# Two-layer hybrid encoder: first constants reordered, gate products between layer 0's last sums and division, score groups in bunches of two and one

## What was changed

- The constants: the iota and the six vector operations for layer 0's distances come before those for layer 1's. TensorE and ScalarE wait only for the vector of ones, the epsilon and the sink, GpSimd for nothing, and ScalarE's fill of layer 0's tables waits for the distances itself. In the first sequence this fill (16 exponentials) stands behind the first norm.
- Layer 0's attention: a pair of heads has its score groups issued as two and then one, instead of each one step ahead. The sums of the pair before stand behind the scores of the single group.
- Behind the last scores, one gate and up product stands before the last sums and one between them and the last division. The norm of block 1 ahead of the feed-forward network is begun in the stream and ended beside the output projection of block 3.
- The first gates of layer 0 leave out block 0, since those products have been done, and go block by block.
- Layer 1: 5 of the 32 output products planned among the last head pair's scores are left over, and all left over come behind the last division.
- A projection or a gate product waits for the pieces of A one by one, instead of for all eight.

```diff
@@ -321,7 +321,7 @@
                 yield from self.piece(other)
         yield from self.rest(other)
 
-    def stream0(self, si, norm2):
+    def stream0(self, si, norm2, norm21):
 
         yield from self.around(self.q0(si, 1), norm2)
         yield from self.around(itertools.chain(self.kv0(si, 2), self.q0(si, 2)), self.norm(0, si, 3, "pool", 6, 2))
@@ -329,56 +329,61 @@
         yield from self.release(4)
         yield from self.q0(si, 3)
         yield from self.out0(si, 0)
-        yield from self.around(itertools.chain(self.out0(si, 1), self.out0(si, 2)),
-                               self.norm(2, si, 0, "pool", 6, 2), self.norm(2, si, 1, "pool", 6, 2))
+        yield from self.around(itertools.chain(self.out0(si, 1), self.out0(si, 2)), self.norm(2, si, 0, "pool", 6, 2),
+                               self.some(norm21, 5))
 
     def attention0(self, si, stream, tiles):
-        groups = [(B, c, g) for B in range(4) for c in range(8) for g in range(3)]
-        done = 0
-        yield ("s0", (si,) + groups[0], 0)
-        for i, (B, c, g) in enumerate(groups):
-            if i + 1 < len(groups):
-                yield ("s0", (si,) + groups[i + 1], (i + 1) % 2)
-            if i >= 3 and g == 1:
-                before = groups[i - g - 1]
+        scored, done, before = 0, 0, None
+        for B, c, some in [(B, c, some) for B in range(4) for c in range(8) for some in ((0, 1), (2,))]:
+            for k, g in enumerate(some):
+                yield ("s0", (si, B, c, g), (scored + k) % 2)
+            if some == (2,) and before is not None:
                 for k in range(3):
-                    yield ("pv0", (si, before[0], before[1], k), self.pt - 4 + k)
-            yield ("e0", (si, B, c, g), i % 2, self.pt)
-            yield ("m0", (si, B, c, g), self.pt)
-            self.pt += 1
-            if i >= 3:
-                before = groups[i - g - 1]
-                if g == 2:
-                    yield ("ln0", (si, before[0], before[1]))
-                    yield ("divide0", (si, before[0], before[1]))
+                    yield ("pv0", (si,) + before + (k,), self.pt - 5 + k)
+            for g in some:
+                yield ("e0", (si, B, c, g), scored % 2, self.pt)
+                yield ("m0", (si, B, c, g), self.pt)
+                scored += 1
+                self.pt += 1
+            if some == (2,):
+                if before is not None:
+                    yield ("ln0", (si,) + before)
+                    yield ("divide0", (si,) + before)
+                before = (B, c)
             yield from self.taken_out()
-            while done < tiles * (i + 1) // 92:
+            while done < min(tiles, tiles * (scored + (some == (0, 1)) * -0.5) // 92):
                 yield from self.product(stream)
                 done += 1
         yield from self.taken_out()
         yield from self.rest(stream)
+
+        self.use_banks([6, 7, 0, 1, 2, 3, 4, 5])
+        yield from self.product(self.gate(0, si, 0, 0, 0, 8))
         for k in range(3):
             yield ("pv0", (si, 3, 7, k), self.pt - 3 + k)
+        yield from self.product(self.gate(0, si, 1, 1, 0, 10))
         yield ("ln0", (si, 3, 7))
         yield ("divide0", (si, 3, 7))
+        yield from self.taken_out()
 
     def layer0(self, si):
         self.use_banks(range(8))
         self.base0 = self.take(("ka", 0))
-        yield ("fill0", si)
         norm2 = self.norm(0, si, 2, "pool", 6, 2)
         if si == 0:
             yield from self.rest(self.norm(0, si, 0, "act", 0))
+            yield ("fill0", si)
             yield from self.rest(self.around(self.kv0(si, 0), self.norm(0, si, 1, "act", 2)))
             yield from self.rest(self.q0(si, 0))
         else:
+            yield ("fill0", si)
             yield from self.rest(self.around(itertools.chain(self.kv0(si, 0), self.q0(si, 0)),
                                              self.final(si - 1, 3, "act", 3), self.norm(0, si, 1, "act", 3)))
         yield from self.rest(self.around(self.kv0(si, 1), self.some(norm2, 4)))
         self.use_banks([6, 7])
-        yield from self.attention0(si, self.stream0(si, norm2), 56)
-        self.use_banks(range(8))
-        yield from self.rest(self.around(self.out0(si, 3), self.norm(2, si, 2, "act", 3)))
+        norm21 = self.norm(2, si, 1, "pool", 6, 2)
+        yield from self.attention0(si, self.stream0(si, norm2, norm21), 56)
+        yield from self.rest(self.around(self.around(self.out0(si, 3), norm21), self.norm(2, si, 2, "act", 4)))
 
     def some(self, gen, n):
 
@@ -401,8 +406,8 @@
         loads = iter(range(f1 - f0))
         if part == 0:
 
-            for k in range(2):
-                for tb in range(3):
+            for tb in range(1 - l, 3):
+                for k in range(2):
                     yield from self.gate(l, si, k, k, tb, 2 * k)
             for k in range(2):
                 yield from self.gate(l, si, k, k, 3, 0)
@@ -417,7 +422,7 @@
 
     def ffn(self, l, si):
         self.use_banks(range(8))
-        yield from self.rest(self.around(self.gates(l, si, 0), self.norm(2 + l, si, 3, "act", 3)))
+        yield from self.rest(self.around(self.gates(l, si, 0), self.norm(2 + l, si, 3, "act", 2)))
         yield from self.rest(self.downs(l, si, 0, 0, 4))
         yield from self.rest(self.gates(l, si, 1))
         yield from self.rest(self.downs(l, si, 1, 0, 1))
@@ -478,7 +483,7 @@
             if slot == 0 and some == (0, 1):
 
                 yield from self.rest(filler)
-                filler, pieces, done, at = (self.projections(si, j + 1), 36, 0, 0) if j < 7 else (final, 32, 0, 0)
+                filler, pieces, done, at = (self.projections(si, j + 1), 36, 0, 0) if j < 7 else (final, 27, 0, 0)
             for k, gi in enumerate(some):
                 yield ("s1", (si, j, slot, gi), (scored + k) % 2)
             if before is not None:
@@ -503,10 +508,11 @@
             while done < min(pieces, pieces * at // 18):
                 yield from self.piece(filler)
                 done += 1
-        yield from self.rest(filler)
         yield from self.sums1(si, *before)
         yield ("ln1", (si, 7, 3))
         yield ("divide1", (si, 7, 3))
+
+        yield from self.rest(filler)
 
     def sums1(self, si, j, slot, some, first):
         for k, gi in enumerate(some):
@@ -645,6 +651,7 @@
         io_d1 = SCR[:, 0:2304].bitcast(I32)
         io_d0 = SCR[:, 2304:3072].bitcast(I32)
         f_a, f_b, f_c = (SCR[:, o:o + 2304].bitcast(F32) for o in (3072, 5376, 7680))
+        nc.gpsimd.iota(io_d0, pattern=[[-1, 384]], base=128, channel_multiplier=1).then_inc(*self.s_iota.up("d0"))
         for kind in range(2):
 
             for h in range(2):
@@ -662,7 +669,6 @@
             nc.gpsimd.iota(view[:, :, 64 - first:64], pattern=[[-1, 4], [-4, first]], base=64,
                            channel_multiplier=1).then_inc(*self.s_iota.up("d1"))
         nc.gpsimd.iota(io_d1[:, 1024:1152], pattern=[[-1, 128]], base=0, channel_multiplier=1).then_inc(*self.s_iota.up("d1"))
-        nc.gpsimd.iota(io_d0, pattern=[[-1, 384]], base=128, channel_multiplier=1).then_inc(*self.s_iota.up("d0"))
         act.wait_ge(self.s_const, "const")
         nc.scalar.activation(out=self.ESINK[:], in_=self.ESINK[:], func=AF.Exp).then_inc(*self.s_act.up("sink"))
         step = 0
@@ -677,9 +683,10 @@
 
         nc.vector.memset(self.ONES[:], 1.0).then_inc(*up())
         nc.vector.memset(self.EPST[:], EPS).then_inc(*up())
-        dve.wait_ge(self.s_iota, "d0")
-        for io, n, thr, dst in ((io_d1, 1152, 64, self.D1[:]), (io_d0, 384, 128, self.D0[:])):
+        self.s_dve.after["ones"] = self.s_dve.count
+        for io, n, thr, dst in ((io_d0, 384, 128, self.D0[:]), (io_d1, 1152, 64, self.D1[:])):
             own()
+            dve.wait_ge(self.s_iota, "d0" if n == 384 else "d1")
             nc.vector.tensor_scalar(out=f_a[:, 0:n], in0=io, scalar1=1.0, scalar2=None, op0=ALU.mult).then_inc(*up())
             nc.vector.tensor_scalar(out=f_b[:, 0:n], in0=io, scalar1=-1.0, scalar2=None, op0=ALU.mult).then_inc(*up())
             own()
@@ -693,11 +700,10 @@
             nc.vector.scalar_tensor_tensor(out=dst, in0=f_b[:, 0:n], scalar=-BIG, in1=f_c[:, 0:n],
                                            op0=ALU.mult, op1=ALU.add).then_inc(*up())
         self.s_dve.after["const"] = self.s_dve.count
-        for q in (self.pe, self.act, self.dve):
-            q.wait_ge(self.s_dve, "const")
-            q.wait_ge(self.s_act, "sink")
+        self.pe.wait_ge(self.s_dve, "ones")
+        act.wait_ge(self.s_dve, "ones")
+        act.wait_ge(self.s_act, "sink")
         dve.wait_ge(self.s_const, "const")
-        self.pool.wait_ge(self.s_dve, "const")
 
 
 
@@ -782,8 +788,8 @@
                 pe.wait_ge(self.s_slot[n % NSLOT], ("unit", n))
                 self.slot_done[n % NSLOT] = (kind if kind != "gate" else "up", step[1])
 
-        def hidden(tb):
-            pe.wait_ge(self.s_dve, self.A_ready[tb])
+        def hidden(tb, kc=7):
```

(6 more changed lines are left out.)

## The program it belongs to

```python
for i in range(2):
    h = rmsnorm(x, norm_mix[i])
    x = x + (window_gqa_sink(h, w_qkv_a[0], w_out_a[0], sink_a[0]) if i == 0
             else dilated_mixture_attention(h, w_qkv_b[0], w_out_b[0]))
    h = rmsnorm(x, norm_ffn[i])
    x = x + (silu(h @ w_gate[i]) * (h @ w_up[i])) @ w_down[i]
return rmsnorm(x, norm_final)

# layer 0, 16 query heads of 64, 4 key heads, |t - s| <= 128:
p   = exp(q . k / 8 - slope[head] * |t - s|)
den = sum_s p
o   = (p @ v) / (den + exp(sink[head]))        # the same as softmax times the sigmoid of the reference
# layer 1: three groups (window, dilation) = (128, 1), (512, 4), (2048, 16),
# merged with softmax weights over their denominators
```

## Baseline

| | |
|---|---|
| time, median of 2 runs | 3923.56 us (3923.44 to 3923.67) |
| the profiled execution's own time | 3921.48 us |
| its span on the slowest core | 3920.4 us (cores: 3916.7 to 3920.4) |
| TensorE (PE) busy | 3772.0 us, 96% |
| VectorE (DVE) busy | 1515.0 us, 39% |
| ScalarE (ACT) busy | 1254.9 us, 32% |
| GpSimd (POOL) busy | 326.9 us, 8% |
| mean granted TensorE clock, per core | 0.989 to 0.992 |
| chain that ended last | PE 86%, ACT 6%, DVE 5%, issue 3% |

### Its profile

The page is one execution under the profiler, slowest core; times in us unless marked ns, Lnnn a source line. Parts: engine busy times, 40 slices in busy tenths (PEclk is TensorE's granted clock), DMA queues, the critical chain, the costliest instruction groups (busy, mean ns, idle before and its releaser), DMA issues.

```text
span 3920.4 us, 70854 instructions; the slowest of 8 cores (3916.7 to 3920.4 us)
## 1 busy us (share of the span) xinstructions
PE 3772.0 (96%) x28480; PEld 1942.5 (50%) x28480; DVE 1515.0 (39%) x2478; ACT 1254.9 (32%) x1858; POOL 326.9 (8%) x546
## 2 busy tenths in 40 slices
PE   6989999999999989999999899999999999899998
PEld 3434444466666644444444344445656666444444
DVE  4672222434343454221366612224333334632214
ACT  4852011323433343101267510122333333421012
POOL 2021000000000000101021110100000000010000
PEclk9999999999999999999999999999999999999999
DMA  4204222122122222404322141312212212232112
GB/s 119 34 5 72 35 44 46 52 35 30 29 31 31 30 64 38 62 11 63 102 87 33 22 73 17 58 31 60 34 28 31 30 29 31 57 54 46 31 26 87
DMA packets 72605, 176.56 MB, mean 45 GB/s; under 512 B 8288, under 2 KB 8288, under 8 KB 69728
## 3 DMA queue, kind: packets, MB, share of 16 engines
q0 software_dynamic: 66816, 121.66, 20.6%
q1 hardware_dynamic: 5472, 50.36, 3.5%
HBM read 268.46 MB, written 25.17 MB: 75 GB/s over the span
## 4 chain that ended last, share of the span: by engine, by line
PE 86%; ACT 6%; DVE 5%; issue 3%; ACTq 0%; DVEq 0%; POOL 0%; POOLq 0%
PE ps L875 30%; PE ps L806 18%; PE ps L886 16%; PE ps L902 7%; ACT PT L1030 2%; PE ps L917 2%; PE ps L863 2%; DVE A L1092 2%; PE ps L952 2%; PE ps L937 2%; PE ps L795 2%; PE ps L941 1%; PE ps L833 1%; PE ps L849 1%; PE ps L853 1%
## 5 line engine op out<-in xcount | busy, mean ns | idle before, releaser
L875 PE MATMUL ps<-A,RING 128*128 128x512 bf16 x5632 | 1222.6, 380 | 14.5 <-DVE xT L1140 8.7
L875 PEld LDWEIGHTS ps<-A,RING 128*128 128x128 bf16 x5632 | 551.5, 98 | 684.2 <-issue 23.9
L806 PE MATMUL ps<-A,RING 128*128 128x512 bf16 x3712 | 839.9, 381 | 27.6 <-DVE A L1092 16.1
L1057 ACT ACTIVATE PT<-ps 128x512 bf16<-128x512 f32 x352 | 210.2, 597 | 1275.3 <-PE ps L875 1275.2
L1149 DVE TENSOR_TENSOR SCR<-ps,PT 128x512 bf16<-128x512 f32 x352 | 243.1, 691 | 968.4 <-PE ps L875 931.8
L886 PE MATMUL ps<-SCR 128*128 128x512 bf16 x2816 | 611.2, 379 | 0.0
L806 PEld LDWEIGHTS ps<-A,RING 128*128 128x128 bf16 x3712 | 349.8, 98 | 468.7 <-issue 76.9
L1030 ACT ACTIVATE PT<-ps 128x1024 bf16<-128x1024 f32 (+2 forms) x320 | 296.3, 969 | 591.0 <-PE ps L917 591.0
L743 POOL DMA_DIRECT2D RING<-wts x376 | 199.5, 537 | 3217.8 <-PE ps L875 1293.8
L886 PEld LDWEIGHTS ps<-SCR 128*128 128x128 bf16 x2816 | 275.6, 98 | 332.2
L902 PE MATMUL ps<-RING,A 128*128 128x128 bf16 x6144 | 373.2, 222 | 6.4 <-DVE SCR L1170 2.2
(11 more groups left out here) (69 smaller groups left out, 2198.7 us busy)
## 6 DMA issues: line engine op xcount, KB each, us to landing
RING<-wts POOLq DMA_DIRECT2D x376, 256.0 KB, 4.5
SCR<-wts POOLq DMA_DIRECT2D x88, 256.0 KB, 7.5
xT<-xin SPq DMA_DIRECT2D x8, 2048.0 KB, 10.0
xs<-xT SPq DMA_DIRECT2D x4, 2048.0 KB, 6.5
xT<-xs SPq DMA_DIRECT2D x4, 2048.0 KB, 13.1
yout<-xT SPq DMA_DIRECT2D x4, 2048.0 KB, 6.8
yout<-xT SPq DMA_DIRECT2D x16, 512.0 KB, 2.9
GAINS<-gains SPq DMA_DIRECT2D x1, 20.0 KB, 1.7
```

The source lines that it names most:

```text
L806: mm = nc.tensor.matmul(PS[bank][:, :], unit(n, kc), A[:, kc, TS[tb]], start=(kc == 0), stop=(kc == 7))
L875: mm = nc.tensor.matmul(PS[bank][:, :], unit(u, kc), A[:, kc, TS[tb]], start=(kc == 0), stop=(kc == 7))
L1057: nc.scalar.activation(out=self.SG[:, sg % NPT, :], in_=PS[bg][:, :], func=AF.Silu).then_inc(*self.s_act.up(("silu", sg)))
```

## Measured

Slower: a run takes 0.65% more time than it did.

The changed kernel takes 3948.77 us (median of 11 runs) against 3924.61 us before (10 runs): a ratio of 1.0065, with a 95% interval of 1.0053 to 1.0077. That is about 24 us slower, where 42 us were forecast to be won.

What follows compares the result with a forecast made beforehand. The prediction took TensorE to bound the kernel almost everywhere, with only its idle stretches and low clock to win back. Its terms, 13 + 20 + 5 + 4 = 42 us, gave 3882 us, range 3860 to 3906.

Steps and rivals of the forecast that it cites:

- Score groups in bunches: 4 us are won.: Layer 0's attention: issuing score groups in bunches means fewer changes between score and projection matmuls, 4 us in all.
- The way to the other side: Bunched scores make TensorE wait for exponentials, 1 us at each of 64 head pairs; early weights eat start's gain: 3966 us.
- The start wins 13 us.: Start: tables behind the first norm, projection following the scaling piece by piece, fewer GpSimd squares beside it: 13 us won.
- The tail of layer 0's attention wins 10 us per sequence.: End of layer 0's attention: two gate products before the division and one norm moved out give back 10 us per sequence, 20 in all.
- The end of layer 1's attention wins 5 us.: End of layer 1's attention: held output products cover the 5.0 us wait for the last division, winning 5 us.

## Afterwards

### Why the prediction was wrong

**The main cause.** The change issues each head pair's score groups as two and then one, instead of each one step ahead. With these bunches the result of a stream product (a projection or an output projection issued between the scores) is carried out of its PSUM bank too late. The stream has two banks; the third product needs the first one's bank. In the changed order VectorE has, ahead of the residual add, the table products of the next scores and the division, and the division itself waits for the sums, a logarithm and an exponential that now stand in the same step. ScalarE has two exponentials of scores ahead of a norm's logarithm. TensorE stood idle for 28.0 us of the first sequence's 213 us between the first and last scores, against 4.3 us of 187 before; 20.0 us of it were waits for a residual add or a norm's logarithm. With only the queues of ScalarE and VectorE reordered, so that evacuations come first, and TensorE's instructions in the same order, the span of core 3 fell from 3944.6 to 3893.8 us; with the score groups one step ahead again (below: the kernel without bunches) it was 3880.7 us. What the last 13.1 us are is open.

**"Score groups in bunches: 4 us are won."** This step failed, and in sign. It counted fewer changes between score and projection matmuls as a gain, though no run shows a price for such a change, and set nothing against it in the sum, since no row of the kernel before showed a wait there. Put alone into the kernel before, the bunches made it 56 us slower (3920.4 to 3976.4 us of span), and taken out of the changed kernel they gave back 63.9. A row of waits of the old order can't show a wait that the new order makes. What could have shown it was the diff: the step of the single group now holds the sums, the division and then the evacuations, where before sums and division were a step apart, and an evacuation came between them.

**The way to the other side, bunched scores that wait for ScalarE's exponentials, 1 us at each of 64 head pairs**, had the right sign and the wrong object. Those waits are 4.5 us in 6 in the first sequence, against 0.9 in 2. The products waited far more: 13.0 us for residual adds and 7.0 us for logarithms. So it is luck that its 64 us lie close to the 56 to 64 us that the bunches cost. Its sum was also wrong by 3 us: with the start's gain and the bunches' 4 us gone, 25 us of the 42 remain and not 22, which gives 3963 us instead of 3966.

**The clock went with it.** In the changed kernel, first the timeline around a wait of 2.33 us for a norm's logarithm, then the windows over it and behind it (the first number behind the comma is TensorE's busy time, the granted clock is the third number from the end):

```profile
73.97 1.90 PE L801 MATMUL ps<-A,ONES 128*128 128x512 bf16 x8
...
78.43 1.73 ACT L1006 ACTIVATE PT<-ps 128x768 bf16<-128x768 f32 x2 [2.40 <-PE ps L839]
...
80.04 0.69 ACT L980 ACTIVATE SCR<-ps,EPST 128x512 f32<-128x512 f32 x1
...
80.88 1.44 PE L812 MATMUL ps<-A,RING 128*128 128x512 bf16 x3 [2.33 <-ACT SCR L980]
```

```profile
78.00:81.00 3.00, 0.67 (x8) 0.34 (x8) 1.30 (x3) 2.48 (x4) 0.00 (x0) 0.95 0.00 0
81.00:84.40 3.40, 3.40 (x10) 1.02 (x10) 0.02 (x1) 0.94 (x2) 0.00 (x0) 0.54 0.00 0
84.40:88.00 3.60, 3.60 (x32) 1.64 (x31) 1.09 (x3) 2.77 (x4) 0.00 (x0) 1.00 0.00 0
```

In the timeline the norm's sum (L801) ends at 75.87 us, and its logarithm (L980) starts at 80.04, behind the two exponentials of scores (L1006). From 78 to 81 us TensorE was busy for 0.67 us of 3. After that idle time the granted clock is 0.54, so mostly the level of 1.2 GHz, for 3.4 us in which about one product is done that takes 1.90 us at 2.4 GHz, and 1.00 again in the window behind. Since 3.4 us at 0.54 lose 1.6, this wait of 2.33 us cost an estimated 3.9. Over the whole stretch of the scores the granted clock was 0.97, against 0.99 before and 1.00 with the groups one step ahead again. The Trainium skill, TensorE: Matmul & The Clock Gate, section "What's actually happening", has the array's clock gated by how busy the array has been of late; the trace agrees with 0.54 behind the idle stretch.

**"The start wins 13 us."** The mechanism was right and the size was off: 4.6 us in the changed kernel (first score of core 3 at 71.1 and 66.5 us; 2.2 to 5.0 over the eight cores), 6.1 in the one without bunches. The first projection did begin 17.2 us earlier (20.93 against 38.09), as the first block's squares started at 13.35 us, close to the 13 us that were estimated for that block's arrival (on core 3 it had landed at 12.0 us before, not at about 9, and at 13.4 now), and its scaling took 5.39 us instead of 11.72, with no squares of GpSimd beside it. But the input and the weights together fill the DMA engines until about 50 us in either order (94 and 95% of the first 50 us). The weight loads are issued 9 us earlier, and yet the two units of the value projection landed at 34.6 and 38.8 us on core 3, against 35.9 and 37.6 before. So the value projection began at 38.21 us, after 5.13 us of waiting for a weight unit (7.1 on core 3). Without that wait it would have begun at 33.08 us, some 12.5 us earlier than before (45.63), which is about the gain that was forecast. It then took 5.60 us against 3.74, with the granted clock at 0.82 to 0.84 on core 3 from 30 to 50 us, behind the wait. The prediction noted the full DMA engines and charged them for the first input block alone, not for the weights that the next products need.

**"The tail of layer 0's attention wins 10 us per sequence."** This held, a little under its size: from the last score to the first down projection the time fell by 7.8 and 7.4 us, and by 9.4 and 9.3 with the bunches taken out, where the scores' stretch also became 2.4 and 1.2 us shorter than before. The wait of 7.0 us for a division and the 2.6 us behind the last one have no rows any more. The low clock went with them: in the 20 us behind the last scores of the first sequence TensorE was busy for 10.41 us at a granted clock of 0.66 before (257 to 277 us), and for 20.00 us at 1.00 in the kernel without bunches (251 to 271 us).

**"The end of layer 1's attention wins 5 us."** The two waits of 2.5 us for the last division are gone, but the same output products now wait 24.0 us for residual adds instead of 19.7 (23.6 without bunches), so that of the 5.0 us only 0.7 came off the waits. From the first to the last of these products the time still fell, from 96.9 to 95.3 us and from 98.6 to 95.8, 4.4 us in all; what the rest of it is wasn't isolated. Without bunches, the two longer stretches that hold layer 1, the feed-forward networks and the passage to the next sequence are 7.4 and 3.9 us shorter; how that divides among the norms' places and the waits piece by piece wasn't isolated either.

Without its bunches the forecast would have been 38 us; measured were 39.7 us of span (3920.4 to 3880.7). That the two agree so well is luck: the start gave 6.1 us instead of 13, and the two stretches with layer 1 and the passage gave 11.3 instead of 5.

### What to carry to other kernels

When a change regroups what an engine is given, go through the order in each of the other engines' queues as well: list for every scarce buffer who empties it and what now stands ahead of that instruction. In this kernel it paid to put an instruction that empties the bank of a product already issued ahead of exponentials and divisions that wait for newer work of TensorE: 50.8 us of core 3's span. The Trainium skill, Perfetto Trace Analysis, section "Matmuls", wants independent groups of matmuls to rotate through banks so that the evacuation of one overlaps the next group; here two banks did rotate before and after the change, and 28.0 us of idle time against 4.3 shows that in this kernel the rotation was worth only what the evacuation's place in its queue allowed.

### What the runs showed of the hardware

VectorE and ScalarE kept to the order in which they were given their work even where a later instruction was ready. On VectorE the add of a product that ended at 183.67 us started at 187.70, right behind the division at 187.09, while VectorE had stood idle for 1.10 us before that division. On ScalarE the logarithm of a sum that ended at 75.87 us started at 80.04, behind two exponentials, while ScalarE had stood idle for 2.40 us before these. The Trainium skill, TensorE: Matmul & The Clock Gate, section "Architectural detail: the array is 16× 32×32, not 1× 128×128", calls these two queues strictly first in, first out; this trace agrees.

VectorE's scalings of a norm took twice as long while GpSimd squared another block. Before the change the first norm's eight scalings, at 26.22 us, took 11.72 us beside such squares (26.24 to 45.82 us), and the second norm's, at 48.29 us, took 5.38 us behind them. In the changed kernel the first norm's have no squares beside them and took 5.39 us; the second norm's began under squares and took 7.80 us. Single instructions show the step. On core 3 of the changed kernel GpSimd's squares end at 46.66 us: the scaling of 128x512 that started at 45.68 took 1.52 us, and the next one, of the same shape, at 47.13, took 0.74. No experiment changed this alone.
